# Where block one's stream multiplies a unit's attention logits: between the two halves of an older unit's transpositions

### Which function is being tuned?

```
for layer in range(DEPTH):                       # block one, 2 layers
    proj = rmsnorm(x) @ w_in[layer]              # q, k, v of four mixers
    o_sb = stick_breaking_attention(...)         # no softmax: a suffix sum over log(1 - beta)
    o_mb = moba_attention(...)                   # causal softmax and bias
    o_ns = nsa_attention(...)                    # compressed + selected + window branch
    o_df = diff_attention(...)                   # (softmax1 - lam * softmax2) @ v
    x = x + concat(o_sb, o_mb, o_ns, o_df) @ w_out[layer]
    x = x + square(relu(rmsnorm(x) @ w_up[layer])) @ w_down[layer]
```

### Which lines change?

`turn(u)` is split. `turn_first(u)` issues the transpositions of head b=0 (in diff: the first t tiles), `turn_rest(u)` those of head b=1 (in diff: the last tile). In step i PE now issues the transpositions' first half of unit i-2, the logits of unit **i+1**, then the second half; a following `turn_values` comes after all of it. Unit 0's logits are issued ahead of the loop, and those of the first quad (unit 26) stay at the head of their own step. ACT's, DVE's, POOL's and SP's programs keep their order and their waits.

```
+                def turn_first(u):
...
+                    if x.kind != "diff":
+                        pe.wait_ge(normed, at + (2 * u + 1))
+                        turn_tiles(u, 0, range(x.t + 1)).then_inc(transposed, 1)
+                    elif x.t > 0:
+                        pe.wait_ge(normed, at + (2 * u + 2))
+                        turn_tiles(u, 0, range(x.t))
+
+                def turn_rest(u):
...
+                    pe.wait_ge(normed, at + (2 * u + 2))
+                    if x.kind != "diff":
+                        turn_tiles(u, 1, range(x.t + 1)).then_inc(transposed, 1)
+                    else:
+                        turn_tiles(u, 0, [x.t]).then_inc(transposed, 2)
...
+                scores(0)
                 for i in range(N_STEPS):
-                    if i < N_UNITS:
+                    if i == QUADS.start:
                         scores(i)
...
                     if 2 <= i < N_UNITS + 2:
-                        turn(i - 2)
+                        turn_first(i - 2)
+                    if i + 1 < N_UNITS and i + 1 != QUADS.start:
+                        scores(i + 1)
+                    if 2 <= i < N_UNITS + 2:
+                        turn_rest(i - 2)
```

More of the change, by code:

```diff
@@ L983, in product, with turn_tiles @@
                               start=True, stop=True).then_inc(scores_ready, 1)
-                def turn(u):
+                def turn_tiles(u, b, tiles):
+                    for j in tiles:
+                        mm = pe.transpose(trp[b][:, j * P:(j + 1) * P], weights_of(u)[:, b, j * P:(j + 1) * P], ident)
+                    return mm
+                def turn_first(u):
                     x = UNITS[u]
@@ L990, in turn @@
                         pe.wait_ge(pt_ready, at + 2 * u)
[L991 to L996, removed]
+                    if x.kind != "diff":
[5 more added lines that the diff above has]
+                def turn_rest(u):
+                    x = UNITS[u]
+                    pe.wait_ge(normed, at + (2 * u + 2))
[3 more added lines that the diff above has]
+                        turn_tiles(u, 0, [x.t]).then_inc(transposed, 2)
                 def values(u):
```

### What does the profiler show before the change?

How to read it: one execution, slowest core, us unless ns; L and a number is a source line. 1 busy time by engine, 2 the same in 40 slices (tenths; PEclk the granted TensorE clock), 3 DMA queues, 4 the chain that set the end, 5 groups by cost and what they waited for, 6 DMA issues and landing times.

```text
span 3220.6 us, 41650 instructions
## 1 busy us (share of the span) xinstructions
PE 3161.6 (98%) x14512; PEld 2521.1 (78%) x14512; DVE 2015.5 (63%) x3096; ACT 773.8 (24%) x1508; POOL 289.5 (9%) x226
## 2 busy tenths in 40 slices
PE   8999999999999999999999999999999999999998
PEld 6766888887668888888887788888888887788887
DVE  6677655676776556645467865445645477764546
ACT  5576100035761000100014430001200044320003
POOL 2100000021000000200012410001000014300001
PEclk9999999999999999999999999999999999999999
DMA  7211322233112222222222222222222222222232
GB/s 249 81 59 60 101 98 95 94 131 98 53 60 101 96 94 97 91 100 92 99 91 93 71 85 97 97 94 91 93 98 98 87 97 85 76 88 98 92 98 71
DMA packets 86879, 301.97 MB, mean 94 GB/s; under 512 B 9387, under 2 KB 10155, under 8 KB 86488
## 3 DMA queue, kind: packets, MB, share of 16 engines
q1 hardware_dynamic: 81300, 287.68, 27.0%
q10 hardware_dynamic: 5444, 12.52, 1.2%
HBM read 298.03 MB, written 6.06 MB: 94 GB/s over the span
## 4 chain that ended last, share of the span: by engine, by line
PE 90%; DVE 4%; ACT 2%; issue 2%; DVEq 1%; DMA 1%; ACTq 0%; SPq 0%
PE acc L627 20%; PE acc L629 20%; PE acc L628 20%; PE acc L1089 2%; PE acc L791 2%; PE acc L1091 2%; PE acc L1090 2%; PE acc L731 2%; PE acc L732 2%; PE acc L730 2%; PE acc L793 2%; PE acc L792 2%; PE outp L1020 1%; PE score L982 1%; PE trans L994 1%
## 5 line engine op out<-in xcount | busy, mean ns | idle before, releaser
L1780 DVE TENSOR_TENSOR wL<-wraw,wH 128x1024 fp32r<-128x1024 f32 x412 | 530.7, 1288 | 31.3 <-issue 0.6
L627 PE MATMUL acc<-opH,wH 128*128 128x512 f32 x1280 | 497.9, 389 | 0.0
L628 PE MATMUL acc<-opL,wH 128*128 128x512 f32 x1280 | 497.9, 389 | 0.0
L629 PE MATMUL acc<-opH,wL 128*128 128x512 f32 x1280 | 497.9, 389 | 0.0
L627 PE MATMUL acc<-hidH,wH 128*128 128x512 f32 x1072 | 417.0, 389 | 0.0
L628 PE MATMUL acc<-hidL,wH 128*128 128x512 f32 x1072 | 417.0, 389 | 0.0
L629 PE MATMUL acc<-hidH,wL 128*128 128x512 f32 x1072 | 417.0, 389 | 0.0
L1775 DVE CAST wH<-wraw 128x1024 fp32r<-128x1024 f32 x412 | 292.8, 711 | 133.7 <-PE acc L629 115.4
L1651 ACT ACTIVATE big<-acc 128x512 f32<-128x512 f32 x84 | 50.5, 601 | 1162.1 <-PE acc L629 1156.0
L629 PEld LDWEIGHTS acc<-opH,wL 128*128 128x128 f32 x1280 | 240.2, 188 | 50.0
L628 PEld LDWEIGHTS acc<-opL,wH 128*128 128x128 f32 x1280 | 240.2, 188 | 49.8
(11 more groups left out here) (379 smaller groups left out, 5036.3 us busy)
## 6 DMA issues: line engine op xcount, KB each, us to landing
wraw<-in_weights SPq DMA_DIRECT2D x507, 512.0 KB, 3.3
wraw<-in_weights SPq DMA_DIRECT2D x32, 384.0 KB, 3.0
big<-bias_scratch ACTq DMA_DIRECT2D x10, 512.0 KB, 3.6
big<-in_par ACTq DMA_DIRECT2D x2, 1536.0 KB, 6.6
bias_scratch<-bias_rows SPq DMA_DIRECT2D x8, 320.0 KB, 8.4
big<-in_x SPq DMA_DIRECT2D x4, 512.0 KB, 8.8
mixT<-bias_scratch ACTq DMA_DIRECT2D x2, 1024.0 KB, 5.8
out_x<-big SPq DMA_DIRECT2D x8, 256.0 KB, 2.6
```

The costliest lines, as they stand in the source:

```text
L627: pe.matmul(accum[:, :], wH[:, slot, w], hi[:, k, :], start=k == 0, stop=False)
L628: pe.matmul(accum[:, :], wH[:, slot, w], lo[:, k, :], start=False, stop=False)
L629: mm = pe.matmul(accum[:, :], wL[:, slot, w], hi[:, k, :], start=False, stop=k == n - 1)
L1780: dve.tensor_tensor(wL[:, slot, :], wraw[:, slot, :], wH[:, slot, :].bitcast(F32), ALU.subtract).then_inc(split_done, 1)
```

### How fast was the old version?

| | us |
|---|---|
| median of 3 runs (lowest, highest) | 3223.28 (3221.17, 3229.8) |
| the profiled execution | 3222.37 |
| its span in the trace | 3220.6 |
| PE busy (share of the span) | 3161.6 (98%) |
| DVE busy | 2015.5 (63%) |
| ACT busy | 773.8 (24%) |
| POOL busy | 289.5 (9%) |

### What was expected?

It took PE to bound the kernel from 118 to 183 us and in moba, with a DVE and ACT chain between; terms summed to +1.32 us a layer, +2.6 in two, giving 3225.9 us, range 3219.5 to 3231.5.

### Did it help?

Run time stayed within half a per cent, up by 0.23%.

| | before | changed |
|---|---|---|
| median, us (lowest to highest, 22 runs each) | 3221.15 (3218.66 to 3229.8) | 3228.97 (3224.99 to 3233.71) |
| the profiled execution | 3222.37 | 3229.63 |
| its span | 3220.6 | 3227.8 |
| its mean granted clock | 0.995 | 0.995 |

The ratio is 1.0023 (95% interval 1.0017 to 1.0029), so the change costs some 7.4 us (5.5 to 9.3). Predicted were +2.6 us and 3225.9, in a range of 3219.5 to 3231.5. The sign was right, and so were the three places that it put first; the size was a third. The prediction's base was the median of three launches, 3223.28; over 22 launches the median of before is 2.1 lower.

A forecast was written before the change was run, and what follows sets the result against it.

The forecast's parts named there:

- the three places that it put first: Steps 6, 10 and 14: values of units 3, 7 and 11 later by 0.50, 0.38 and 0.71 us.
- the signs named for the profile after: Idle of 0.3 to 0.8 before those values, tile spacing 0.17 then 0.11, unit 19's bias 1.3 to 1.7 later, diff length unchanged.
- values of units 3, 7, 11 wait for copies: Nsa units: b=1 tiles follow the logits, so nothing covers ACT's copy before the values; +1.59 us a layer.
- re-entry after logits, to unit 18: PE, units 3 to 18: transpositions after logits lose less than wide products; 0.05 saved for each of nine groups, -0.45 us.
- handovers, units 19 and 23: Stick units: DVE's bias waits for the tile now behind the logits; +0.09 us at each unit.
- values of unit 31: Step 33: one tile behind quad 34 delays ACT's copy and the values at 245.80; +0.20 us, bounds 0 and 0.4.
- unit 42's logits, unit 39's values: Moba: a tile that ran under unit 42's wait for DVE now runs after it; +0.06 us.
- rest of moba: Moba: cheaper re-entry after three groups of logits, -0.15 us, and unit 47's logits starting earlier, -0.11 us.
- the list of places: Places where values or DVE were taken to wait for a moved tile: steps 6, 10, 14, 34 and stick units.
- Rival 1: Copies are no new wait and PE's order alone counts; -0.5 us a layer, 3222.3 us; chance 0.12.
- rival 2: Nothing moves on the path: late values are absorbed later or tiles and logits only swap; 3223.3 us; chance 0.14.
- Rival 3: New waits before values in steps 6, 10, 14 make the clock fall, 1.7 us each; 3236 us; chance 0.06.

The follow-up runs named there:

- only4: The kernel before with only the logits of steps 5, 9, 13 and 33 moved between the halves; 3228.93 us, ratio 1.0018 to before.
- no_chain: The changed kernel with steps 3, 5, 9, 13, 17 to 22 and 33 back in the old order; 3221.73 us, ratio 1.0002 to before.
- after_again: The changed kernel, unchanged, run and profiled again beside the kernel before; 3228.01 us, ratio 1.0019 to before.
- sticks: The kernel before with the logits moved in steps 17 to 22 alone; 3222.49 us, ratio 1.0005 to before.
- late2: The kernel before with the logits moved in steps 31 and 41 alone; 3221.45 us, one launch.
- only33: The kernel before with the logits (quad 34) moved in step 33 alone; 3224.30 us, one launch.

### Why was the prediction right, and where it was short?

The median, 3228.97, lies in the stated range, the change has the forecast sign, and the waits stand where they were foreseen. That the time fell inside is in part the width of the range: the measured 7.4 us are near three times the forecast 2.6, and some 2 of them were not foreseen by any term. Of the signs named for the profile after, most came or nearly so (idle before the values of units 3, 7 and 11: 0.69, 0.25 and 0.78; tiles 0.17 apart and then 0.11). Two did not: unit 19's bias is 1.8 to 1.9 later and not 1.3 to 1.7, and the diff part has not kept its length, but has grown by about 0.75 between the values of units 23 and 39.

Its terms for one layer, and what was found. The column found has its source in brackets.

| term | predicted | found |
|---|---|---|
| values of units 3, 7, 11 wait for copies | +1.59 | +1.8 (only4) |
| re-entry after logits, to unit 18 | -0.45 | -0.32, -0.22 (no_chain) |
| step 3 and the rest up to there | 0 | about +0.1 (what remains of after_again's 1.55 to 1.66) |
| handovers, units 19 and 23 | +0.18 | +0.4 (sticks) |
| step 31's opL | 0 | +0.25 (late2) |
| values of unit 31 | +0.20 | +0.26 (only33) |
| unit 42's logits, unit 39's values | +0.06 | +0.27 (late2) |
| rest of moba | -0.26 | -0.04 and -0.10 (after_again, units 39 to 47) |
| sum | +1.32 | +2.65 (after_again) |

**The copies.** The mechanism and the arithmetic held: from the first tile to the second half 1.38 was worked out and 1.38 measured (133.34 to 134.72), and the second half lasted 0.66 as worked out. What was short are the signals. From the last tile's end to the copy nothing was taken, and it is 0.03 (162.48 to 162.51). The last step, from copy to values, was taken as 0.05 everywhere, as at unit 3; at unit 11 it is 0.14 (copy 162.51 for 0.60, values 163.25), and was 0.15 before already (160.27 + 0.59 to 161.01). It stood in the rows.

**The re-entry.** The saving is there and is smaller than 0.05 a group: 0.22 to 0.32 up to unit 15 in no_chain, where seven groups of logits have moved by then (those of units 3, 7, 8, 11, 12, 15 and 16), so 0.03 to 0.05 for each. Behind the logits the first tile is followed by the next after 0.17, as behind values, but a single tile there has a record of 0.33 and not 0.27.

**The handovers.** The prediction had the tile end 0.27 after its start and DVE begin 0.09 later. It takes 0.33, and DVE begins 0.13 after it (183.74 + 0.33 to 184.20): 0.10 too little, twice.

**The step that failed**, and made the size wrong, is the list of places. It asked of steps 6, 10, 14 and 34 whether values wait for the tile, and of stick units whether DVE does. The same question was not put to step 31, where an eviction stands behind the copy on ACT, nor to step 41, where unit 42's late logits push the tile behind them; there the prediction only moved the tile out of a wait (+0.06) and didn't ask who reads it. One block of wide products follows there and takes 0.9, but tile, copy and signals take 1.1 from the logits' end, so it is not cover enough. These two places are 0.46 of the 1.33 missing a layer, and the stick handovers another 0.2. The copies, the re-entry and the missing gain in moba make up about 0.2 each.

**The expected gains in moba** (-0.26) are nearly absent, and only -0.04 to -0.10 shows. Why is not known.

**The rivals.** Rival 1 (PE's order alone) and rival 2 (nothing on the path) fell with the idle of 0.69 before unit 3's values and with only4. The late values weren't absorbed in the diff part either: its DVE slack lies in between handovers, and the shift only grows from unit 23 to 39. Rival 3 named the clock between 118 and 183 us, and there it stayed at 1.00. In the first profile after, the fall came on the values of unit 31 instead (the shift is +2.4 at 239 us and +5.65 at the layer's end, of which the order explains some 0.7, so the fall cost about 2.5); in layer two before had one that the changed kernel shed a part of (-0.8 to -1.0). These come and go with the profile of one kernel, after and after_again, and are not a cost of the order as far as shown.

### What carries over to other kernels?

When one group of work moves out from between a producer and its consumer, ask what it covered. A copy of 0.6 us with its signals needs that much of other work behind it on PE, or the consumer waits. Put the question to every step by rule, not only to those that look exposed: what is the last instruction that the moved work now stands ahead of, who reads its result, and what stands behind that reader on its engine. What was missed here lay at places where the answer is two engines away. And with falls of a clock worth 1 to 3 us in a profile, compare two profiles by the shift of like instructions, place by place, and take a second profile of both before putting a jump down to the change.

### What did the runs show of the hardware that was not expected?

- The time of a kernel goes with its mean granted clock, at a rate that depends on the order of the work: 3225.3, 3228.3, 3229.7 and 3232.6 at 0.997, 0.996, 0.995 and 0.994 in the changed kernel's runs, and 3221.0, 3221.1, 3222.3 and 3224.9 in the 96 of before. Most of the changed kernel's spread of 8.7 us goes with it.
- A fall can cost nothing. Near the end of the kernel every profile has 7 to 16 us at the lower clock, and the way from the stream's end to the kernel's end is the same within 0.5 us.
- The place of a fall moves from profile to profile of the same code: at 219.9 us and 247.2 us in one profile of the changed kernel, and in the other the second is absent and the values of unit 31 ran at full clock.
- A lone transposition behind a group of logits has a record of 0.33, one in a row of them 0.27, and the wide product behind it starts 0.09 after it (185.32 to 185.41), so on PE the switch costs little even where ACT or DVE sees 0.06 more.
